# A two-layer trunk with its layers written out, values projected tile by tile, and the next layer's norm placed among the gates

## What was changed

- Layers are Python loops (`for L in range(DEPTH)`), so every engine's program holds both, and semaphore values are constants.
- x is loaded in four tiles with a semaphore each, then g_mix behind the first tile, then the value, query and key weights, then positions and the other small loads. The tables of sines are made after the first query and key splits.
- The value weights' high parts have an array of their own; low parts are written over the weights. PE makes all chunks of one tile before the next tile.
- In layer one of two, the next layer's norm, transposes and splits stand between the gates; the last tile's transposes stand behind the first value tile.
- Value weights of the next layer are loaded behind the experts' results, query and key weights after the last gate, latent weights after the values. Slots 1 and 2 of the ring of expert weights change places; w_g is loaded one pair earlier; emb lies in slot 0.

```diff
-            sp.dma_start(h, x_v).then_inc(loaded.sem, 16)
-            sp.dma_start(pos_i[:], ...).then_inc(loaded.sem, 16)
+            for t in range(NT):
+                sp.dma_start(h[:, t], x_v[t]).then_inc(h_in[t], 16)
+                if t == 0:
+                    sp.dma_start(g_norm[:, 0], io["g_mix"].rearrange("l (p c) -> p l c", c=DC)).then_inc(mix_in, 16)
...
+            load_v(0)
+            load_qk(0)
...
-            with sp.Fori(0, DEPTH) as L:
+            for L in range(DEPTH):
...
+                sp.wait_ge(v_done.sem, v_done.at(L, NT))
+                sp.dma_start(w_lat, w_in_v[L][:, :, 3 * SBW:IN]).then_inc(w_lat_in.sem, 16)
...
-                sp.wait_ge(emb_done.sem, emb_done.at(L, 2 * NT))
-                alone(sp)
+                if L + 1 < DEPTH:
+                    load_v(L + 1)
+                sp.wait_ge(gate_done.sem, gate_done.at(L, 2 * NT))
+                if L + 1 < DEPTH:
+                    load_qk(L + 1)
...
@@ ScalarE, behind the gates of the first layer
+                    gate(0)
+                    gate(1)
+                    gate(2)
+                    mean_square(3, 0, ple_out, 2)
+                    gate(3)
+                    for k in range(4):
+                        v_high(L + 1, k)
+                    gate(4)
+                    x_high(L + 1, 0)
+                    mean_square(3, 1, ple_out, 4)
+                    gate(5)
+                    gate(6)
+                    mean_square(3, 2, ple_out, 6)
+                    x_high(L + 1, 1)
+                    for k in range(4, DC):
+                        v_high(L + 1, k)
+                    gate(7)
+                    mean_square(3, 3, ple_out, 8)
+                    x_high(L + 1, 2)
+                    x_high(L + 1, 3)
...
@@ VectorE, the same place
+                    turned(2, 3, 2)
+                    scaled_by(L + 1, 0, 1)
+                    embed(5)
+                    embed(6)
+                    mix_turned(L + 1, 1, 4)
+                    scaled_by(L + 1, 0, 2)
+                    for k in range(4, DC):
+                        v_low(L + 1, k)
+                    embed(7)
+                    mix_turned(L + 1, 2, 4)
+                    scaled_by(L + 1, 0, 3)
+                    mix_turned(L + 1, 3, 4)
+                    x_low(L + 1, 3)
...
@@ TensorE
-                norm(0)
-                pe.wait_ge(x_lo_ready.sem, x_lo_ready.at(L, NT))
...
+                def values(t):
+
+                    pe.wait_ge(x_lo_ready[t].sem, x_lo_ready[t].at(L, 1))
+                    for c in range(DC):
+                        if t == 0:
+                            pe.wait_ge(v_lo_ready.sem, v_lo_ready.at(L, c + 1))
+                        for j, (x, w) in enumerate(((x_hi, v_hi), (x_lo, v_hi), (x_hi, v_lo))):
+                            last = pe.matmul(ps(t), x[:, c, t * P:(t + 1) * P], w[:, c],
+                                             start=(c == 0 and j == 0), stop=(c == DC - 1 and j == 2))
+                    last.then_inc(v_done.sem, 1)
...
-                for c in range(DC):
-                    by_tokens(c, c, SBW, c == 0, c == DC - 1)
+                for t in range(NT):
+                    values(t)
+                    if L and t == 0:
+                        pe.wait_ge(mix_T.sem, mix_T.at(L, 2 * (NT - 1)))
+                        mix_turn(L, NT - 1, 4)
...
+                    if L + 1 < DEPTH and k in (3, 6, 7):
+                        n = {3: 0, 6: 1, 7: 2}[k]
+                        if n:
+                            pe.wait_ge(mix_T.sem, mix_T.at(L + 1, 2 * n))
+                        else:
+                            pe.wait_ge(emb_out.sem, emb_out.at(L, 2 * NT))
+                        mix_turn(L + 1, n, 4)
```

More of the change, by code:

```diff
@@ L102, in _program @@
     RING = 3
-    SLOT_AT = [at + e * EXPERT for at in (ARENA + W_UP + DC * D, ARENA, LATENT) for e in range(2)]
+    SLOT_AT = [at + e * EXPERT for at in (ARENA + W_UP + DC * D, LATENT, ARENA) for e in range(2)]
     w_gu = [cut(at, 2, DC, DE) for at in SLOT_AT]
@@ L138, in _program @@
     v_mla = cut(SLOT_AT[1] + NH * S, NT, SBW)
-    PART = ARENA + W_IN
-    x_tile = [cut(PART + b * D, DC, P) for b in range(2)]
+    Y_AT = LATENT + 2 * EXPERT
+    tok_x = [cut(XT + b * D, D) for b in range(2)]
+    xgT = [cut(at, DC, P) for at in (Y_AT + 2 * D, XT + 2 * D)]
+    y_out = [cut(Y_AT + b * D, D) for b in range(2)]
+    assert Y_AT + 3 * D <= WORDS
+    w_e = cut(LATENT + DC * D, PC, D)
+    p_tok = cut(LATENT + (DC + PC) * D, NT, PE_IN)
+    pT = cut(LATENT + (DC + PC) * D, PC, S)
+    back = [cut(XT - 2 * (3 - b) * D, 2, D) for b in range(3)]
+    EMB = ARENA + W_UP + DC * D
+    emb = cut(EMB, NT, D)
+    gate_s = [cut(O_SB + b * HALF, HALF) for b in range(2)]
+    X_TILE = EMB + NT * D
+    x_tile = [cut(X_TILE + b * D, DC, P) for b in range(2)]
     x_hi = rounded("x_hi", XT, DC, S)
     x_lo = rounded("x_lo", X_LO, DC, S)
[L144 to L147, removed]
+    V_HI = X_TILE + 2 * D
+    v_hi = rounded("v_hi", V_HI, DC, SBW)
+    w_hi = [rounded(f"w_hi{b}", V_HI + DC * SBW + b * 512, 512) for b in range(4)]
+    assert V_HI + DC * SBW + 4 * 512 == XT
+    v_lo = rounded("v_lo", ARENA, DC, SBW)
+    qk_lo = rounded("qk_lo", ARENA + DC * SBW, DC, 2 * SBW)
+    lat_lo = rounded("lat_lo", ARENA + DC * 3 * SBW, DC, LAT)
+    rope_k = cut(ARENA + W_IN, 4, 1, ROPE // 2)
+    assert ARENA + W_IN + 4 * ROPE // 2 <= SLOT_AT[1]
+    QK0, QK_UNITS = 0, 2 * 2 * NPAIR
     LAT0 = QK0 + QK_UNITS
@@ L155, in _program @@
     pTr = cut(XN + 4 * S, 2, 2, S)
[L157 to L167, removed]
     silu = [cut(XN + b * 3 * DE, DE) for b in range(2)]
@@ L210, in _program @@
     inv_freq = sb("inv_freq", [ROPE // 2])
-    ang, turn, red = (cut(XT + k * NT * ROPE // 2, NT, ROPE // 2) for k in range(3))
+    ang, turn, red = (cut(O_SB + k * NT * ROPE // 2, NT, ROPE // 2) for k in range(3))
     k_rot = sb("k_rot", [NT, ROPE])
@@ L246, in at @@
             return L * self.per_layer + (self.credit + k)
-    STEPS_DVE, STEPS_POOL, STEPS_ACT = 142, 20, 48
     NORMS = 3 * NT
     const_ready = Signal("const_ready", 0)
-    loaded = Signal("loaded", 0)
+    h_in = [nc.alloc_semaphore(f"h_in{t}") for t in range(NT)]
+    pos_in, mix_in = nc.alloc_semaphore("pos_in"), nc.alloc_semaphore("mix_in")
     gains_in = Signal("gains_in", 0)
+    GAINS = 16 * (2 + 6 * DEPTH)
     r_in = Signal("r_in", 2 * 16)
@@ L392, in _, with load_v, load_qk @@
             down_v = io["w_down"].rearrange("l (n e) (p c) f -> (l n) p e (c f)", e=2, c=EC)
-            for k, name in enumerate(("g_mix", "g_moe", "g_ple")):
+            def load_v(L):
+                sp.dma_start(w_v, w_in_v[L][:, :, 2 * SBW:3 * SBW]).then_inc(w_v_in.sem, 16)
+            def load_qk(L):
+                for k in range(2):
+                    cols = slice(k * SBW, (k + 1) * SBW)
+                    sp.dma_start(w_qk[:, :, cols], w_in_v[L][:, :, cols]).then_inc(w_qk_in[k].sem, 16)
+            load_v(0)
+            load_qk(0)
+            sp.dma_start(pos_i[:], io["positions"][0].rearrange("(t p) -> p t", p=P),
+                         allow_slow_non_contiguous=True).then_inc(pos_in, 16)
+            for k, name in ((1, "g_moe"), (2, "g_ple")):
                 sp.dma_start(g_norm[:, k], io[name].rearrange("l (p c) -> p l c", c=DC)).then_inc(gains_in.sem, 16)
@@ L475, in _ @@
                             e = sp.value_load(xtra_i[0:1, bass.ds(j + 2, 1)], min_val=0, max_val=NE - 1)
-                            one = w_pair[1][:, 0]
+                            one = w_pair[0][:, 0]
                             sp.dma_start(one[:, 0:DC * DE], e_v[0][L * NE + e]).then_inc(x_w, 16)
@@ L554, in _, with mix_root, x_low @@
             layer = [None]
-            with pool.Fori(0, DEPTH) as L:
+            for L in range(DEPTH):
                 layer[0] = L
[L557 to L563, removed]
-                    pool.tensor_tensor(x_lo[:, :, t * P:(t + 1) * P], x_tile[t % 2], x_hi[:, :, t * P:(t + 1) * P].bitcast(fp32),
-                                       ALU.subtract).then_inc(x_lo_ready.sem, 1)
+                def mix_root(of, t):
+                    root(rstd[:, t:t + 1], ms[:, t:t + 1], squared, squared.at(of, t + 1), rooted)
+                def x_low(of, t):
+                    pool.wait_ge(x_hi_ready.sem, x_hi_ready.at(of, t + 1))
+                    pool.tensor_tensor(x_lo[:, :, t * P:(t + 1) * P], x_tile[t % 2], x_hi[:, :, t * P:(t + 1) * P].bitcast(fp32),
+                                       ALU.subtract).then_inc(x_lo_ready[t].sem, 1)
+                if L == 0:
+                    for t in range(NT):
+                        mix_root(0, t)
+                    for t in range(NT - 1):
+                        x_low(0, t)
                 pool.wait_ge(in_done.sem, in_done.at(L, LAT0))
@@ L686, in _ @@
             act.sem_inc(y_free.sem, 2)
-            act.wait_ge(loaded.sem, 32)
             for t in range(NT):
+                act.wait_ge(h_in[t], 16)
```

(165 more changed lines are left out.)

154 lines of the change are left out of this document (69 added, 85 removed).

## What the kernel has to compute

```python
h = x
for i in range(2):
    hn = rmsnorm(h, g_mix[i])
    proj = hn @ w_in[i]            # 1024 x 2208
    q_sb, k_sb, v_sb, c_q, c_kv, k_r = split(proj)   # 512, 512, 512, 384, 256, 32 columns
    o_sb = stick_breaking_attention(q_sb, k_sb, v_sb)
    o_mla = latent_attention(c_q, c_kv, k_r, cos, sin)
    h = h + concat(rmsnorm(o_sb), rmsnorm(o_mla)) @ w_out[i]
    h = h + hier_moe(rmsnorm(h, g_moe[i]), ...)      # group top-1, expert top-2 of 32
    gate = sigmoid(rmsnorm(h, g_ple[i]) @ w_pg[i])
    h = h + gate * (p[i] @ w_pe[i])
return rmsnorm(h, g_final)
```

## Where the time went without the edit

| | |
|---|---|
| median of 3 runs | 1412.34 us (1408.05 to 1417.85) |
| profiled execution, its span | 1418.38 us, 1416.6 us |
| PE busy, mean granted clock | 1174.2 us (83%), 0.925 |
| DVE, ACT, POOL busy | 35%, 25%, 15% |
| chain that ended last | PE 63%, DMA 17%, DVE 8%, ACT 4%, issue 4% |
| stretch 20 to 25 us | 394 GB/s moved |
| stretch 709 to 730 us | PE clock 0.66, 21 us between last gate and projection |
| one tile's steps | square 1.06, its read 0.19, root 0.30 + 0.57, scaling 1.35, 8 transposes 1.97 (slow clock) or 1.04, gain 1.29, x_hi 1.06, x_lo 2.35 on POOL or 1.21 on DVE |

### Profiler output for the unedited kernel

One profiled execution on the slowest core, in us unless ns is written; L12 is line 12 of the kernel. 1 busy time (PEld: TensorE's weight loads), 2 busy tenths in 40 slices (PEclk: granted clock), 3 DMA queues, 4 the chain that ended last, 5 costly groups with the idle time before them and its releaser, 6 DMA issues.

```text
span 1416.6 us, 15433 instructions
## 1 busy us (share of the span) xinstructions
PE 1174.2 (83%) x5492; PEld 658.9 (47%) x5492; DVE 493.8 (35%) x997; ACT 347.6 (25%) x748; POOL 206.6 (15%) x273
## 2 busy tenths in 40 slices
PE   1998888998399877879959988889965997877896
PEld 1887555654333322224448875555543333222342
DVE  5235544723331211105252445454344211111243
ACT  4224444500011111113133334454010111111221
POOL 4002331010111111000020134201001111100001
PEclk8999999999599999999979998999976999999998
DMA  7101003041979999979000100033146999999701
GB/s 262 60 16 49 1 0 120 1 193 52 367 314 419 421 421 420 422 283 355 20 2 1 63 1 1 1 119 132 77 172 265 419 420 421 421 421 410 268 0 74
DMA packets 66763, 279.23 MB, mean 197 GB/s; under 512 B 16896, under 2 KB 17920, under 8 KB 41856
## 3 DMA queue, kind: packets, MB, share of 16 engines
q1 hardware_dynamic: 57472, 261.48, 46.0%
q0 software_dynamic: 9216, 16.80, 3.2%
HBM read 271.95 MB, written 23.07 MB: 208 GB/s over the span
## 4 chain that ended last, share of the span: by engine, by line
PE 63%; DMA 17%; DVE 8%; issue 4%; ACT 4%; SPq 3%; DVEq 0%; POOL 0%; ACTq 0%; POOLq 0%
DMA low<-in_w_up 13%; PE bank L1615 10%; PE bank L1569 8%; PE bank L1713 8%; PE bank L1377 7%; PE bank L1393 6%; PE bank L1632 4%; PE bank L1410 4%; PE bank L1421 3%; DMA high<-in_w_up 3%; PE bank L1700 2%; PE bank L1483 2%; PE bank L1491 2%; PE bank L1356 2%; ACT high L823 1%
## 5 line engine op out<-in xcount | busy, mean ns | idle before, releaser
L1713 PE MATMUL bank<-high,low 128*128 128x512 f32 x256 | 111.4, 593 | 3.0 <-DVE low L961 3.0
L1569 PE MATMUL bank<-low,high 128*128 128x512 f32 x256 | 112.9, 595 | 0.0
L1211 DVE TENSOR_TENSOR high<-high,bank 128x256 f32<-128x256 f32 x32 | 19.4, 605 | 264.4 <-ACT high L847 264.4
L944 DVE TENSOR_TENSOR w_lo<-low,w_hi 128x512 fp32r<-128x512 f32 (+1 forms) x80 | 56.2, 706 | 123.8 <-ACT w_hi L720 123.7
L1615 PE MATMUL bank<-low 128*64 128x512 f32 x384 | 88.3, 614 | 12.2 <-DMA low<-in_w_up 12.2
L1632 PE MATMUL bank<-low,high 128*64 128x512 f32 x352 | 80.4, 597 | 15.0 <-ACT high L849 15.0
L1615 PE MATMUL bank<-low,high 128*64 128x512 f32 x320 | 80.9, 663 | 14.2 <-DMA low<-in_w_up 14.2
L595 POOL TENSOR_TENSOR low<-low 128x128 f32<-128x128 f32 (+3 forms) x64 | 65.9, 1049 | 153.6 <-DVE low L1038 153.6
L1377 PE MATMUL bank<-w_hi,x_hi 128*128 128x336 f32 (+1 forms) x192 | 70.8, 369 | 18.3 <-DVE x_lo L980 10.2
L847 ACT ACTIVATE high<-bank 128x256 f32<-128x256 f32 x32 | 12.3, 384 | 296.0 <-PE bank L1615 296.0
L1713 PEld LDWEIGHTS bank<-high,low 128*128 128x128 f32 x256 | 48.0, 190 | 60.9 <-issue 57.4
(11 more groups left out here) (243 smaller groups left out, 1970.7 us busy)
## 6 DMA issues: line engine op xcount, KB each, us to landing
low<-in_w_gate SPq DMA_DIRECT2D x22, 2048.0 KB, 26.4
low<-in_w_up SPq DMA_DIRECT2D x22, 2048.0 KB, 31.5
low<-in_w_down SPq DMA_DIRECT2D x22, 2048.0 KB, 31.9
high<-in_w_gate SPq DMA_DIRECT2D x10, 2048.0 KB, 30.0
high<-in_w_up SPq DMA_DIRECT2D x10, 2048.0 KB, 35.6
high<-in_w_down SPq DMA_DIRECT2D x10, 2048.0 KB, 34.9
low<-in_w_in SPq DMA_DIRECT2D x6, 2048.0 KB, 13.8
low<-in_w_out SPq DMA_DIRECT2D x2, 4096.0 KB, 13.4
```

What stands on the lines that cost most here:

```text
L944: dve.tensor_tensor(unit_part(w_lo, k), unit_weights(k), unit_part(w_hi, k).bitcast(fp32), ALU.subtract).then_inc(lo_ready.sem, 1)
L1569: last = pe.matmul(ps(2 * (k % 2) + kind), oT[kind][:, m, t * P:(t + 1) * P], w_o[:, c, half * HALF:(half + 1) * HALF], start=(m == 0), st ...
L1713: last = pe.matmul(ps(6 + k % 2), xT[:, c, t * P:(t + 1) * P], w_g[:, c, cols], start=(c == 0), stop=(c == DC - 1))
```

## Expected

The prediction took the change to act where TensorE has run dry, before each layer's input projection. It summed 1412 - 16 (layer one) - 20 (boundary) - 2 (written-out layers) = 1374 us, range 1362 to 1390.

## Measured

New time over old: 0.9739, so faster.

The kernel after takes 1377.82 us (median of 4 runs, 1375.68 to 1383.81); the kernel before, on the same chip, 1412.74 us (4 runs). The ratio is 0.9739, with a 95% interval from 0.9708 to 0.9771, which is 37 us of 1413, or 32 to 41.

A forecast was written before the change was run, and what follows sets the result against it.

The forecast's parts named there:

- two large terms: Before the input projections: 16 us saved in layer one and 20 us saved at the layer boundary.
- One small term: Layers written out in Python drop the loop's jump and its register arithmetic: 2 us saved.
- Start: Layer one's projection: first square near 5 us, first value matmul at 18, values end near 43 instead of 59.3; 16 us saved.
- the 96 matmuls to begin slow: Layer one's value matmuls: 24.3 us as now begun slow, against 21.8 at the query and key rate.
- the wait for the value splits: Layer one's first tile waits for the value splits one by one, adding a little more to 24.3 us.
- 13 small loads: Kernel before, layer one: value weights are asked for behind 13 small loads, and the projection begins at 35.06 us.
- Boundary: Between last gate and layer two's projection: gap of 21.3 us shrinks to about 3.5 of transposes; 20 us saved in all.
- slow clock: Layer two's projection at the boundary: 3 us of slow clock go, since TensorE arrives warm.
- Written-out layers: Dropping the loop's jump and its register arithmetic saves 2 us, subtracted beside the 16 and 20.
- Query and key weights late: Layer two's query and key weights, loaded after the last gate, have 22 us for 4 MB.
- The way to end slower: ScalarE and VectorE work among gates, or doubled-program instruction fetches, stall TensorE: about 1420 us; slower by over 1%: 0.02.

## Afterwards

### Why the prediction was right

The kernel gained 37 us because TensorE no longer stands idle for the norm and splits ahead of each layer's projection: in the traces layer one's queries begin 17.7 us earlier, and the way from layer one's gates to layer two's queries is 20.3 us shorter. With 1374 us predicted and 1377.8 measured, the sum and its two large terms held. One small term was counted apart that belonged to another. That the three terms add up to the 38 us of the traces is in part luck, as the start's saving was put 1.7 us too low and the term counted twice is 2 us.

- **Start, predicted 16 us saved, measured 17.7.** The prediction had the first square near 5 us, the first value matmul at 18 and the end of the values near 43. They came at 4.22, 17.85 and 41.6; before, the values ended at 59.3. It took the 96 matmuls to begin slow, as before. They did not: TensorE had made 32 transposes from 8.05 us on, the first three tiles' at the slow pace (1.92 to 1.97 us for eight) and the fourth's at the fast one (1.07 us), and the value matmuls started some 0.23 us apart from the second on. The step that was off in the other direction is the wait for the value splits, put at a little: one stall of 1.43 us at 20.22. Which of the two costs is paid differed between two runs: with the norm behind the gates, which leaves this part of the program as it is, the fourth tile's transposes took 1.94 us, the first six value matmuls were 0.43 us apart, no stall followed, and the queries began at 41.6 all the same. The prediction counted 13 small loads ahead of the value weights; there are 16, and the sum does not use the number.
- **What made the start's saving.** With the loads put back in their old order the queries start at 54.1, with the chunk-by-chunk order over all tiles put back at 54.7 (53.2 in a second trace of this start), with both as in the change at 41.4, and before at 59.2. So the tile order without the loads gives 5.1 us, the load order without the tiles 4.5 to 6.0, and both 17.8. The second figure is too low for the load order as such: that kernel keeps VectorE's new order, with eight value splits ahead of the last two tiles, which at the layer boundary cost 4.7 us against the old one. The load order with VectorE's old order was not run; 9 to 11 us is an estimate for it, from 4.5 to 6.0 and 4.7. Early input is of less use while TensorE waits for the last tile's low part, and early tiles are of little use while VectorE waits for the last small load: its first scaling starts at 17.77 us with the loads put back, and at 6.58 in the kernel after. In both single cases TensorE also begins its value matmuls at the slow pace.
- **Boundary, predicted 20 us saved, measured 20.3.** The prediction had three of four tiles turned between the gates and the last tile's chain of 11 us hidden under value matmuls. The chain took 11.4 us from the last gate to the last low part, and TensorE waited 0.3 us in it. The prediction had the gap of 21.3 us shrink to 3.5 us of transposes, and 3 us of slow clock go. The gap became 0.6 us, with 1.8 us more among the gates and 1.1 among the values for transposes and the short wait: 3.5 in all, as predicted. The value matmuls took 24.9 us before and 22.4 after without that 1.1, so the slow clock was worth 2.5. With the norm put behind the gates again the stage from the first gate to the queries took 11.7 us more (95.2 instead of 83.5), with TensorE waiting for all four tiles again 11.8 more, and with both 21.8 more. So here the two halves add up. Against the kernel before the steps are 3.2 us less for the written-out layers, 4.7 more for the new order on VectorE with neither half in place, and 21.8 less for the two halves: together the 20.3.
- **Written-out layers, predicted 2 us on top.** With only its layers written out, the kernel before measured 2.4 us less, with an interval from 5.8 less to 1.0 more; the trace shows 3.2 us, all of it at the boundary, where 2.9 us of issue time on VectorE at the loop's jump go. This is part of the 21.3 us gap and so of the 20.3 us, and not a term beside it. Register arithmetic cost nothing that shows: layer one from its first query matmul to its first gate matmul took 592.5 us with the layers written out and 591.8 before. The step "I give that 2 us", for the loop's jump and its register arithmetic, counted that time twice; the two gaps give 38.0 us by themselves, and the prediction's three terms gave the same 38.
- **Query and key weights late, predicted harmless.** They are asked for at 692.88, after the last gate, and the queries followed the values at 716.9 with no wait.
- **The way to end slower did not come.** The gate stage, from first gate matmul to the last one's end, grew from 57.8 to 59.6 us, and the two tiles turned inside it take 0.87 us each on TensorE. The doubled program showed no stall of TensorE: layer one from queries to gates took 591.8 us in both kernels.

The Trainium skill, "TensorE: Matmul & The Clock Gate", Part 1, gives a matmul of 512 columns a start-to-start time of 426.7 ns at 1.2 GHz and 215.7 ns at 2.4 GHz. The traces agree with the first: in the kernel before the value matmuls begin 0.43 us apart, at a granted clock of 0.52 between 35 and 40 us. For the second they show 0.227 us, which is 43.52 us for 192 query and key matmuls, and the measurement decides.

### What to carry to other kernels

Before a stage whose first matmul waits for a chain over several engines, look for work that needs only part of the chain's output: with the values made one tile at a time, the last tile's 11.4 us chain ran under the first tiles' matmuls. Reordering loads and reordering the compute that eats them should be tried together: putting either back lost 12 to 13 of the 17.8 us here. The engines that feed the stage need an order that goes with it: VectorE's new order cost 4.7 us where TensorE still waited for all tiles. A hardware loop over two large layers cost some 3 us at its jump in the trace and nothing measurable elsewhere.

### What the runs showed of the hardware

**VectorE and GpSimd can hold each other up.** The view of the value splits' low parts in the kernel after (tile v_lo: min, median and max ns, first and last start):

```profile
L1024 DVE TENSOR_TENSOR v_lo<-low,v_hi x8: 677/678/2858, 16.7 to 23.1; 128x512 fp32r<-128x512 f32 x8
```

One of eight equal subtractions took 2858 ns instead of 678. It ran from 17.31 to 20.17 us, over GpSimd's x_lo, which ran from 16.82 to 19.61, and it is the one that TensorE then waited 1.43 us for. With the norm behind the gates the order fell the other way in the same place, as the timeline of that run shows:

```profile
16.59 4.95 DVE L993 TENSOR_TENSOR v_lo<-low,v_hi 128x512 fp32r<-128x512 f32 x8
16.70 7.11 POOL L586 TENSOR_TENSOR x_lo<-low,x_hi 128x1024 fp32r<-128x1024 f32 x1 [1.04 <-ACT x_hi L738]
```

There VectorE's eight went through in 4.95 us and GpSimd's subtraction took 7.11 us instead of 2.36. The Trainium skill, "SBUF — State Buffer", section "SBUF: two separate sides", says that a shared pair of ports is an exclusive lock: of a VectorE instruction with two SBUF inputs and a GpSimd one that reads SBUF, the one that starts first has it for the whole instruction, and the other is blocked. The first row agrees: VectorE's ended 0.56 us behind GpSimd's, about the 0.68 us that it takes alone. The second agrees in that GpSimd was blocked, but for all eight and not for one: they ended at 21.54 and GpSimd at 23.81, 2.27 us later, which is what it takes alone. Which engine loses, and by how much (2.2 us or 4.7), changed between two runs whose program is the same up to this point.

**The granted clock can read full while matmuls run slow.** With the loads put back in their old order the windows view gives a granted clock of 1.00 from 30 to 34 us, with the matmuls 0.43 us apart; in the run where TensorE waited for all four tiles first, the same pace stands at a granted clock of 0.50:

```profile
30.00:32.00 2.00, 1.94 (x5) 1.58 (x6) 2.00 (x4) 0.00 (x0) 0.00 (x0) 1.00 1.05 388
```

```profile
30.00:35.00 5.00, 4.82 (x11) 3.80 (x12) 2.24 (x4) 0.00 (x0) 0.00 (x0) 0.50 0.34 36
```

The first transposes of the kernel after show the same: 1.92 to 1.97 us for eight between 8 and 15 us, the slow pace, at a granted clock of 1.00. The spacing of matmuls of one kind is the safer reading. Kinds must not be mixed: the gate matmuls, whose operands are not split, start 0.43 us apart while the eight transposes between them take the fast 1.04 us. What makes the two readings differ stays open.

**The clock moves single stages by some microseconds.** The latent attention of layer two took 44.4 us at a granted clock of 1.00 in the kernel after, and 48.4 at 0.93 with the same code in the run that had only the loads put back. A difference of 4 us in one trace of this kernel is no evidence for a change.
